# Level scores in three runs inside the next large product, and every engine's steps in a new order, on eight cores

## The edit

The scores of the five levels came out as one run of TensorE work after the transposes of M. Now M holds the transposes and the shortest level; the other four levels go out in two further runs, of two levels each, inside the large product that BESIDE names, after its third and sixth k-step where it has one tile, and after the sixth k-step of the first tile and the third of the second where it has two. The list of steps is replaced by a new one, and AHEAD moves single steps ahead of others on one engine alone, so that the engines no longer share one order. Among the moves: at the start the first weights and the constants are fetched before the token rows (XT), ScalarE rounds the first weights (W 0) before it squares the rows (XA 0), the second weights are fetched before the x columns, and the second round of turned probabilities and of weighing (PT, PV) is in other places between the scores (SC). Arithmetic and buffers are the same.

```diff
-    s = [("XT", 0), ("WD", 0), ("CD",), ("XC", 0), ("WD", 1), ("XA", 0), ("W", 0), ("X", 0), ("LB",), ("W", 1)]
-            s += [("F", 0, 0, 0), ("F", 0, 1, 0), ("XA", 1), ("FE", 0, 0, 0)]
-            s += input_steps(0, 0, [("X", 1), ("T", 0, 0, 0), ("FE", 0, 1, 0)])
-            s += [("F", 0, 0, j), ("T", 0, 1, j - 1), ("FE", 0, 0, j), ("XA", j + 1), ("F", 0, 1, j), ("S", 0, j - 1), ("T", 0, 0, j)]
...
-    s += [("W", 5), ("LE", 0, 0), ("LL", 0, 0), ("F", 1, 0, 0), ("FE", 1, 0, 0)] + input_steps(1, 0)
-    s += [("M", 0, 0), ("LA", 0, 1), ("T", 1, 0, 0), ("L", 0, 1), ("I", 1, 1, 0), ("F", 1, 1, 0), ("FE", 1, 1, 0), ("F", 1, 0, 1), ("T", 1, 1, 0), ("FE", 1, 0, 1), ("U", 0, 0)]
-    s += [("LE", 0, 1), ("LL", 0, 1), ("I", 1, 1, 1), ("O", 0, 0), ("S", 1, 0), ("IE", 1, 1), ("F", 1, 1, 1)]
-    s += [("T", 1, 0, 1), ("FE", 1, 1, 1), ("F", 1, 0, 2), ("M", 0, 1), ("T", 1, 1, 1), ("FE", 1, 0, 2), ("F", 1, 1, 2), ("U", 0, 1), ("S", 1, 1)]
-    s += [("LE", 1, 0), ("V", 0, 0), ("LL", 1, 0), ("V", 0, 1), ("W", 9), ("V", 0, 2), ("M", 1, 0), ("LA", 1, 1), ("L", 1, 1), ("V", 0, 3), ("U", 1, 0)]
-    s += [("LE", 1, 1), ("V", 0, 4), ("O", 1, 0), ("LL", 1, 1), ("V", 0, 5), ("WD", 10), ("W", 10), ("ZA", 0, 0), ("ZA", 0, 1), ("ZE", 0)]
-    s += [("WD", 11), ("M", 1, 1), ("KP", 0, 0, 0), ("U", 1, 1), ("KP", 0, 0, 1), ("O", 1, 1), ("RT",), ("K", 0, 0)]
...
+STEPS = [
+    ("WD", 0), ("CD",), ("W", 0), ("XT", 0), ("WD", 1), ("XC", 0), ("XA", 0), ("XT", 1), ("XC", 1), ("X", 0), ("W", 1), ("F", 0, 0, 0), ("F", 0, 1, 0), ("LB",), ("XT", 2), ("XA", 1),
+    ("I", 0, 0, 0), ("FE", 0, 0, 0), ("X", 1), ("XT", 3), ("T", 0, 0, 0), ("I", 0, 0, 1), ("XC", 2), ("XC", 3), ("XA", 2), ("F", 0, 0, 1), ("FE", 0, 1, 0), ("IE", 0, 0), ("F", 0, 1, 1),
+    ("T", 0, 1, 0), ("X", 2), ("FE", 0, 0, 1), ("I", 0, 1, 0), ("XA", 3), ("I", 0, 1, 1), ("T", 0, 0, 1), ("S", 0, 0), ("FE", 0, 1, 1), ("F", 0, 0, 2), ("IE", 0, 1), ("X", 3),
+    ("T", 0, 1, 1), ("F", 0, 1, 2), ("FE", 0, 0, 2), ("I", 0, 2, 0), ("T", 0, 0, 2), ("I", 0, 2, 1), ("FE", 0, 1, 2), ("S", 0, 1), ("F", 0, 0, 3), ("IE", 0, 2), ("F", 0, 1, 3), ("WD", 2),
...
+    ("F", 1, 0, 0), ("W", 5), ("XN",), ("S", 0, 2), ("LE", 0, 0), ("I", 1, 0, 0), ("LL", 0, 0), ("I", 1, 0, 1), ("IE", 1, 0), ("M", 0, 0), ("I", 1, 1, 0), ("FE", 1, 0, 0), ("LA", 0, 1),
+    ("T", 1, 0, 0), ("F", 1, 1, 0), ("F", 1, 0, 1), ("FE", 1, 1, 0), ("T", 1, 1, 0), ("U", 0, 0), ("F", 1, 1, 1), ("FE", 1, 0, 1), ("L", 0, 1), ("T", 1, 0, 1), ("I", 1, 1, 1), ("LE", 0, 1),
+    ("O", 0, 0), ("LL", 0, 1), ("S", 1, 0), ("F", 1, 0, 2), ("FE", 1, 1, 1), ("IE", 1, 1), ("M", 0, 1), ("F", 1, 1, 2), ("T", 1, 1, 1), ("I", 1, 2, 0), ("FE", 1, 0, 2), ("U", 0, 1),
+    ("T", 1, 0, 2), ("F", 1, 0, 3), ("FE", 1, 1, 2), ("I", 1, 2, 1), ("S", 1, 1), ("F", 1, 1, 3), ("IE", 1, 2), ("WD", 6), ("O", 0, 1), ("I", 1, 3, 0), ("W", 6), ("LA", 1, 0),
+    ("I", 1, 3, 1), ("WD", 7), ("W", 7), ("Q", 1), ("IE", 1, 3), ("WD", 8), ("T", 1, 1, 2), ("Z", 1), ("W", 8), ("V", 0, 0), ("L", 1, 0), ("WD", 9), ("LE", 1, 0), ("V", 0, 1), ("W", 9),
+    ("LL", 1, 0), ("V", 0, 2), ("M", 1, 0), ("V", 0, 3), ("LA", 1, 1), ("S", 1, 2), ("L", 1, 1), ("U", 1, 0), ("V", 0, 4), ("LE", 1, 1), ("V", 0, 5), ("WD", 10), ("O", 1, 0), ("LL", 1, 1),
+    ("ZA", 0, 0), ("W", 10), ("ZA", 0, 1), ("WD", 11), ("M", 1, 1), ("KP", 0, 0, 0), ("U", 1, 1), ("KP", 0, 0, 1), ("O", 1, 1), ("KP", 0, 1, 0), ("W", 11), ("RT",), ("KP", 0, 1, 1),
+    ("KP", 0, 2, 0), ("K", 0, 0), ("KP", 0, 2, 1), ("WD", 12), ("K", 0, 1), ("K", 0, 2), ("W", 12), ("WD", 13), ("KP", 1, 0, 0), ("W", 13), ("QA", 0), ("KP", 1, 0, 1), ("KP", 1, 1, 0),
+    ("ZE", 0), ("KP", 1, 1, 1), ("K", 1, 0), ("KP", 1, 2, 0), ("KP", 1, 2, 1), ("K", 1, 1), ("WD", 14), ("K", 1, 2), ("W", 14), ("QA", 1), ("V", 1, 0), ("WD", 15), ("V", 1, 1), ("V", 1, 2),
+    ("V", 1, 3), ("KL", 0), ("V", 1, 4), ("W", 15), ("V", 1, 5), ("WD", 16), ("MT",), ("SC", 0), ("ZA", 1, 0), ("SC", 1), ("EX", 0), ("ZA", 1, 1), ("WD", 17), ("EX", 1), ("W", 16, 0),
...
+    ("PV", 6, 4), ("NS", 12), ("PT", 7, 2), ("N", 13), ("PT", 7, 3), ("PV", 7, 0), ("N", 14), ("PT", 7, 4), ("PV", 7, 1), ("NS", 13), ("PV", 7, 2), ("PV", 7, 3), ("AO", 6), ("MA", 1),
+    ("N", 15), ("PV", 7, 4), ("NS", 14), ("NS", 15), ("Y", 0), ("MA", 2), ("AO", 7), ("W", 18), ("MA", 3), ("W", 19), ("Y", 1), ("Y", 2), ("Y", 3), ("E",),
+]
...
+AHEAD = {
+    "tensor": (
+        (("QA", 0), ("KP", 1, 0, 0)),
+    ),
+    "vector": (
...
+        (("XA", 2), ("T", 0, 0, 0)), (("XA", 1), ("LB",)), (("W", 1), ("X", 0)),
+    ),
...
+    "gpsimd": (
...
+}
...
+BESIDE = {("I", 1, 1, 0): (0, 0), ("F", 1, 1, 2): (0, 1), ("V", 0, 3): (1, 0), ("KP", 0, 0, 0): (1, 1)}
 F_PAST = [s for s in STEPS if s[0] == "F" and s[3] < PAST]
 KT_USES = [s for s in STEPS if s[0] in "TM"]
 ROPED = [s for s in STEPS if s[0] in ("K", "QA")]
...
             return S["xl_odd_done" if k % 2 else "xl_even_done"], KT // 2 * c + k // 2 + 1
-        def walk(handlers):
-            for step in STEPS:
+        def order_of(engine):
+
+            steps = list(STEPS)
+            for step, ahead_of in AHEAD.get(engine, ()):
+                steps.remove(step)
+                steps.insert(steps.index(ahead_of) if ahead_of else len(steps), step)
+            return steps
+
+        def walk(engine, handlers):
+            for step in order_of(engine):
                 if step[0] in handlers:
                     handlers[step[0]](*step[1:])
...
                 if k % PIECE == PIECE - 1 and k < KT - 1:
                     last.then_inc(S["w_spent"], 1)
-            def product(dst, lhs, rhs, new_group=None, last_use=False):
+            def levels_beside(step, k, tiles=1, tile=0):
+
+                at = (2, 5) if tiles == 1 else (5, KT + 2)
+                if step in BESIDE and tile * KT + k in at:
+                    pair = at.index(tile * KT + k)
+                    level_pair(*BESIDE[step], pair)
+
+            def product(dst, lhs, rhs, new_group=None, last_use=False, beside=None):
                 for k in range(KT):
                     w_wait(new_group, k)
...
                     last = nc.tensor.matmul(dst, a_lo, b_hi, start=False, stop=(k == KT - 1))
                     if last_use:
                         spent(last, k)
+                    if beside:
+                        levels_beside(beside[0], k, *beside[1:])
                 return last
             def products(dsts, lhs, rhs, group, last_use=False):
...
                             last.then_inc(S["f_mm"], 1)
                     if j == PAST and z == 1:
                         spent(last, k)
+                    levels_beside(("F", p, z, j), k)
             def turn_keys(p, z, j):
                 use = KT_USES.index(("T", p, z, j))
...
                     last = products(dsts, lambda i, k: state_tile(j, tiles[i], k), lambda i, k: w(k), 4 * p + 1 if j == 0 else None, j == PAST)
                 else:
                     for i, t in enumerate(tiles):
-                        last = product(dsts[i], lambda k: state_tile(j, t, k), w)
+                        last = product(dsts[i], lambda k: state_tile(j, t, k), w, beside=(("I", p, j, b), 2, i))
                 last.then_inc(S["i_mm"], 1)
             def states(p, j):
...
                 else:
                     pe.wait_ge(S["u_done"], 4 * KT)
-                def tile(ap, c):
-                    return ap[:, c * P:c * P + P]
-
                 for c in range(4):
-                    last = nc.tensor.transpose(bank[4][:, c * P:c * P + P], tile(k_level[128], c), ident[:, :])
+                    last = nc.tensor.transpose(bank[4][:, c * P:c * P + P], k_level[128][:, c * P:c * P + P], ident[:, :])
                 last.then_inc(S["kt_mm"], 1)
+                for c in range(4):
+                    nc.tensor.matmul(level_out(0)[:, c, :], kbase[:, c * P:c * P + P], qbase[:, c * NEAR:c * NEAR + NEAR], start=True, stop=True)
+
+            def level_pair(p, z, pair):
+
                 q_level = {8: q8, 16: q16, 32: q32, 64: q64}
-                for l in range(5):
+                for l in (2 * pair + 1, 2 * pair + 2):
+                    h = LEVELS[l - 1]
                     for c in range(4):
-                        queries_ = slice(c * NEAR, c * NEAR + NEAR)
-                        if l == 0:
-                            last = nc.tensor.matmul(level_out(0)[:, c, :], tile(kbase, c), qbase[:, queries_], start=True, stop=True)
-                        else:
-                            h = LEVELS[l - 1]
-                            dst = level_out(l)[:, c, :].rearrange("p (n h) -> p n h", h=h // 2)
-                            last = nc.tensor.matmul(dst, tile(k_level[h], c), later(q_level[h][:, queries_], h), start=True, stop=True)
-                last.then_inc(S["lev_mm"], 1)
+                        dst = level_out(l)[:, c, :].rearrange("p (n h) -> p n h", h=h // 2)
+                        last = nc.tensor.matmul(dst, k_level[h][:, c * P:c * P + P], later(q_level[h][:, c * NEAR:c * NEAR + NEAR], h),
```

(51 more changed lines are left out.)

## The program it belongs to

```python
D_MODEL, SEQ, HG_HEADS, HG_CHUNK, AT_HEADS = 1024, 2048, 4, 64, 8
def hgrn2_mixer(q, f_logit, i, lb):
    # S_t = diag(f_t) S_{t-1} + (1-f_t) outer i_t;  o_t = S_t^T q_t
...
        b = jnp.cumsum(gc, axis=2)
        o_inter = jnp.einsum('bhck,bhkv->bhcv', qc * jnp.exp(b), state)
        diff = b[:, :, :, None, :] - b[:, :, None, :, :]
        decay = jnp.exp(jnp.where(causal, diff, -jnp.inf))
        scores = jnp.einsum('bhtk,bhtsk,bhsk->bhts', qc, decay, kc)
        o_intra = jnp.einsum('bhts,bhsv->bhtv', scores, vc)
...
def reference(x, norm_w, w_in, hgrn_lb_logits, hg_norm_w, w_out, final_norm_w):
...
        u = rms_norm(h, norm_w[layer])
        proj = jnp.einsum('bsd,dc->bsc', u, w_in[layer].astype(jnp.float32))
        hg_q, hg_f, hg_i, hg_z, at_q, at_k, at_v, at_z = jnp.split(proj, split_points, axis=-1)
...
        o_hg = o_hg.reshape(B, S, HG_WIDTH) * jax.nn.silu(hg_z)
...
        for window, dilation in DILATED_PATTERNS:
            o_i, lse_i = dilated_window_attention(q, k, v, window, dilation)
...
        o_at = jnp.sum(mix_w * jnp.stack(outs, axis=0), axis=0)
        o_at = o_at.reshape(B, S, AT_WIDTH) * jax.nn.silu(at_z)
        mixed = jnp.concatenate([o_hg, o_at], axis=-1)
        y = jnp.einsum('bsc,cd->bsd', mixed, w_out[layer].astype(jnp.float32))
        h = h + y.astype(h.dtype)
    return rms_norm(h, final_norm_w).astype(x.dtype)
```

## Baseline

| | |
|---|---|
| median of 3 runs | 528.37 us (lowest 527.5) |
| the profiled execution's own time | 529.89 us |
| its span, slowest core (5) | 528.1 us; cores 519.5 to 528.1 |
| mean granted TensorE clock, core 4 (span 519.5 us) / core 5 (528.1 us) | 0.992 / 0.982 |
| busy: TensorE, VectorE, ScalarE, GpSimd | 493.8, 289.1, 196.6, 151.9 us |
| chain that ended last: TensorE / VectorE / ScalarE / DMA | 86% / 7% / 3% / 2% |
| TensorE's idle time before the first matmul of the norms (L551) | 21.2 us |
| TensorE's next waits: for xl, for kp, for gate, for Ab | 2.9, 1.4, 1.0, 0.8 us |

### Profiler output for the unedited kernel

One profiled execution on the slowest core, in us unless ns is written; L12 is line 12 of the kernel. 1 busy time (PEld: TensorE's weight loads), 2 busy tenths in 40 slices (PEclk: granted clock), 3 DMA queues, 4 the chain that ended last, 5 costly groups with the idle time before them and its releaser, 6 DMA issues.

```text
span 528.1 us, 8701 instructions; the slowest of 8 cores (519.5 to 528.1 us)
## 1 busy us (share of the span) xinstructions
PE 493.8 (94%) x3544; PEld 465.1 (88%) x3544; DVE 289.1 (55%) x593; ACT 196.6 (37%) x366; POOL 151.9 (29%) x146
## 2 busy tenths in 40 slices
PE   0199899999999999999999999999999998999995
PEld 0189798989999898899999998898999997999995
DVE  0667766641597276620185572186463146899914
ACT  3474737342512021212232230023221238777542
POOL 0563131324730000001543012044250301333481
PEclk9999999999997999999999798999999999999999
DMA  8978272013700000002550031255656997200412
GB/s 232 330 241 239 83 234 85 1 34 107 220 21 2 0 1 2 0 1 81 145 155 1 1 98 63 93 181 194 188 179 181 219 233 205 76 6 1 148 52 81
DMA packets 26807, 58.31 MB, mean 110 GB/s; under 512 B 3216, under 2 KB 4880, under 8 KB 26512
## 3 DMA queue, kind: packets, MB, share of 16 engines
q1 hardware_dynamic: 26768, 57.76, 36.3%
HBM read 47.52 MB, written 6.55 MB: 102 GB/s over the span
## 4 chain that ended last, share of the span: by engine, by line
PE 86%; DVE 7%; ACT 3%; DMA 2%; issue 1%; POOL 1%; SPq 0%; POOLq 0%; DVEq 0%; ACTq 0%
PE bank L518 13%; PE bank L519 12%; PE bank L520 12%; PE bank L572 5%; PE bank L574 5%; PE bank L573 5%; PE bank L763 3%; PE bank L782 3%; PE bank L659 3%; PE bank L534 3%; PE bank L533 3%; PE bank L532 3%; PE bank L795 3%; DMA xtok<-in_x_tok 2%; PE bank L614 2%; PE bank L824 1%
## 5 line engine op out<-in xcount | busy, mean ns | idle before, releaser
L1015 POOL TENSOR_TENSOR w_lo<-w_raw,w_hi 128x512 fp32r<-128x512 f32 x80 | 104.1, 1325 | 127.7 <-ACT w_hi L843 122.6
L518 PE MATMUL bank<-w_hi,xh 128*128 128x256 f32 x224 | 65.2, 291 | 0.0
L519 PE MATMUL bank<-w_lo,xh 128*128 128x256 f32 x224 | 64.3, 287 | 0.0
L520 PE MATMUL bank<-w_hi,xl 128*128 128x256 f32 x224 | 64.3, 287 | 0.0
L843 ACT CAST w_hi<-w_raw 128x512 fp32r<-128x512 f32 x80 | 46.6, 619 | 38.5 <-DMA w_raw<-in_w_all 38.2
L518 PEld LDWEIGHTS bank<-w_hi,xh 128*128 128x128 f32 x224 | 44.1, 197 | 0.2 <-issue 0.2
L519 PEld LDWEIGHTS bank<-w_lo,xh 128*128 128x128 f32 x224 | 44.1, 197 | 0.0
L520 PEld LDWEIGHTS bank<-w_hi,xl 128*128 128x128 f32 x224 | 43.9, 196 | 0.0
L572 PE MATMUL bank<-xh,w_hi 128*128 128x512 f32 x96 | 39.1, 407 | 2.9 <-POOL xl L1015 2.9
L573 PE MATMUL bank<-xl,w_hi 128*128 128x512 f32 x96 | 38.4, 400 | 0.0
L574 PE MATMUL bank<-xh,w_lo 128*128 128x512 f32 x96 | 38.4, 400 | 0.0
(11 more groups left out here) (224 smaller groups left out, 1422.4 us busy)
## 6 DMA issues: line engine op xcount, KB each, us to landing
w_raw<-in_w_all SPq DMA_DIRECT2D x80, 256.0 KB, 3.7
xtok<-in_x_tok SPq DMA_DIRECT2D x16, 512.0 KB, 9.0
x_raw<-in_x_cols SPq DMA_DIRECT2D x12, 512.0 KB, 12.0
ks<-keys SPq DMA_DIRECT2D x16, 336.0 KB, 10.6
keys<-turned SPq DMA_DIRECT2D x8, 512.0 KB, 4.4
b_raw<-in_x_cols SPq DMA_DIRECT2D x4, 512.0 KB, 10.3
qd<-turned SPq DMA_DIRECT2D x16, 128.0 KB, 2.7
tab<-in_rope SPq DMA_DIRECT2D x1, 1344.0 KB, 5.7
```

The costliest lines, as they stand in the source:

```text
L518: nc.tensor.matmul(dst, a_hi, b_hi, start=(k == 0), stop=False)
L519: nc.tensor.matmul(dst, a_hi, b_lo, start=False, stop=False)
L520: last = nc.tensor.matmul(dst, a_lo, b_hi, start=False, stop=(k == KT - 1))
L1015: return nc.gpsimd.tensor_tensor(dst, a, b, op)
```

## Timing with the edit

Change in run time: +0.31%.

The changed kernel takes 530.11 us (median of 11 executions), the kernel before 528.59 us (median of 11). The ratio is 1.0031, with a 95% interval of 1.0019 to 1.0043: slower by 0.3%. Both profiled executions have nearly the same spans, 519.5 to 528.1 us before and 523.0 to 527.7 us after, so the sum hides what moved.

| stage | before | after | difference |
|---|---|---|---|
| start of the execution to the first product (F) | 24.0 | 26.1 | +2.1 |
| first product to the turned readout (MT): all four level stages lie in it | 399.6 | 392.5 | -7.1 |
| MT to the output product (Y): the attention | 72.2 | 78.3 | +6.1 |
| output product to the end | 28.6 | 28.5 | -0.1 |
| span | 524.5 | 525.5 | +1.0 |

What follows compares the result with a forecast made beforehand. TensorE was taken to bound the kernel, working 493.8 of 528.1 us. From 528.4, 7 us for the clock, 1.5 for the start and 0.9 elsewhere came off: 519 us, 8 times in 10 between 514 and 526.

Steps and rivals of the forecast that it cites:

- The clock: Level stages: splitting the 4.14 us run of narrow matmuls prevents most of the half clock, 7 us back, 8.5 at most.
- the start: Before the first product: first weights ahead end an overlap, rows arrive later; net 1 to 2 us gained, 1.5 in the sum.
- The prediction's check: Whole kernel: core 4, at clock 0.992, already ends at 519.5 us, taken to support the sum of 519.
- The term of diag: Start: four small VectorE operations take 4.85 us beside GpSimd's rounding of the first weights; ending the overlap gains up to 4 us.
- The term of the rows: Start: token rows are fetched behind 1 MB more and behind the constants, costing some 3 us.
- Elsewhere the new orders can save perhaps 2 of the 7 us of waits, and may cost as much.: TensorE's waits outside the start and level stages: perhaps 2 us saved or as much lost; 0.9 us gained in the sum.
- strongest way to the other side: Clock falls anyway, rows 4 us later with diag contended, attention order adds 3 us: 535 us; over 2% slower, chance 0.04.

## Review

### Why the prediction was wrong

The prediction said 519 us, 1.8% faster, from 528.4; the kernel took 530.11 us, 0.3% slower than before.

**The main cause.** The clock came back as forecast, and a new stall in the attention took most of it away again, a later start the rest. The changed orders put two things ahead of what the attention needs first. SyncE fetches 2.7 MB of keys before it spreads the second half of the queries, and ScalarE rounds weight group 16 (the first weights of the output product) before it takes the turned readout out of the banks. Both then land about 10 us after their issue or release (queries 8.5 to 10.6 us in the median by core, 2.7 before; group 16 9.7 to 11.4 us by core). ScalarE stands, its part of the turned readout is late, VectorE takes the second scores behind it, and TensorE waits 4.8 to 6.5 us for its third scores. The attention, from the turned readout to the output product, took 78.3 us against 72.2. With both moves undone in the changed kernel, and nothing else, it took 72.6 us, and the kernel 524.96 us, 0.74% faster than the kernel before beside it (529.24 us; ratio 0.9926, 0.9904 to 0.9948). Of the 11.1 us between 519 and 530.11, about 7.0 are the attention (6.1 lost where 0.9 was to be gained) and 3.6 the start (2.1 lost where 1.5 was to be gained).

**Right: the clock, in cause and size.** The prediction said that the dense run of narrow level matmuls drops the clock, and that the split gives back 7 us, 8.5 at most. Windows of the changed kernel show 1.00 behind all level stages, and the stretch with these stages fell from 399.6 to 392.5 us on the mean of the eight cores, by 7.1 us. The half clock of before, 14.5 us on that mean, was worth 7.3. With the new orders kept and the levels in one run again, the half clock came back (13.6 us of it on the mean of cores 0 to 3, 14.5 before the change) and the stretch took 6.0 us longer. So it is the split that keeps the clock. The prediction's check, that core 4 already ended at 519.5 us at a clock of 0.992, was none for the whole sum: core 4 was the fastest core and the time goes by the slowest, and 2.5 of its 8.6 us ahead of core 5 came from an earlier first product (23.7 against 26.2 us).

**Not seen: the split needs the new order.** The split put alone into the old order also kept most of the clock (2.6 us at half against 14.5), but the stretch took 400.0 us against 399.6: the level results come later by the product they are spread over, and TensorE idles 4 to 7 us between 150 and 350 us of the run, against 0 to 2 before. That is 4.1 of the 6.0 us that the clock gave back; what took the rest stays open. The new orders alone were worth 1.5 us in this stretch, and both together 7.4 (cores 0 to 3). So the clock's gain reached the time only with the new orders. The prediction booked all of it to the split and the new orders at about zero; that its sum for this stretch came out right was in part luck, as the change held both.

**Wrong: the start.** The prediction expected 1 to 2 us gained; the first product began 2.1 us later on the mean of the eight cores. The term of diag (the small VectorE operations that TensorE first waits for) was right: 4.85 us became 0.88 (up to 4 us forecast). The term of the rows, which are now fetched behind the first weights and the constants, was too small: 3 us were forecast, and diag starts 5.2 us later on the mean of the cores (3.8 on core 5), so that the norms' matmuls begin 1.2 us later in spite of the faster diag. Left out was a third term, which stands in the diff: the second weights, 1 MB, are now fetched ahead of the x columns. From the norms' matmuls to the first product it takes 0.9 us more than before; on core 5 VectorE begins on the columns 1.4 us after the norms are there, released by the columns' fetch. With the start alone put back, the first product began 2.5 us earlier and the spans fell by 1.5 us. Diag took 4.85 us while GpSimd rounded weights for 4.92 us, and 0.88 us with GpSimd idle. The Trainium skill, SBUF — State Buffer, section SBUF: two separate sides, calls the pair of ports that some VectorE operations share with GpSimd an exclusive lock, which the one that starts first holds for its whole instruction. By that rule, the trace agrees: 4.85 us beside the rounding, 0.88 us without it.

**Wrong: "Elsewhere the new orders can save perhaps 2 of the 7 us of waits, and may cost as much."** This is the step that failed. The prediction booked all reordering outside the start and the level stages as 0.9 us gained, without a reason of its own, and the attention alone lost 6.1 us. Before the change TensorE waited there for only 1.7 us by name. A wait list of the kernel before tells what is late in the old order; it cannot tell what a new order makes late. The prediction's strongest way to the other side did name waits of the attention, 3 us of them, but with a chance of 4% for a loss of over 2%, and it named none of the engines' lists. What would have shown it: ScalarE's and SyncE's new lists read against each other. Group 16 can be fetched only once the last values' product has left its slot, just before the turned readout, and ScalarE's list in AHEAD puts its rounding of it ahead of that readout.

**The stall had a second price.** After 6.3 us without a matmul TensorE came back at half clock for about 7 us (windows of 0.66, 0.50, 0.50, 0.63), 3.4 us lost. On the mean of the eight cores TensorE's idle time in the attention rose from 1.9 to 6.0 us and the half clock cost 3.2 us. Together that is 7.3 us where the attention became 6.1 us longer; no run assigns the difference of 1.2 us. The Trainium skill, TensorE: Matmul & The Clock Gate, section HAM oscillation — how this bites in real kernels, describes a kernel that comes back from each wait for a transfer at the lower clock. By that, the trace agrees: 1.00 before the wait, 0.50 behind it.

**Two causes in a row hid each other.** With only the rounding of group 16 put back behind the readout, ScalarE stood at the same place for the queries, and of 6.1 us in the attention 3.7 us went (cores 0 to 3). With only the queries put back ahead of the keys, 4.6 us went and the kernel took 527.95 us; group 16 then landed after 4.3 to 8.5 us, and on five of eight cores some of the stall stayed. Over all executions the mean span of cores 0 to 3 was 525.5 us, 522.1 with either of the two put back and 520.5 with both. So neither is clearly the larger, and the order of the queue makes the wait for group 16 longer. The Trainium skill, DMA: Bandwidth & Descriptors, section Queues, rings and completion order, says that each DMA engine consumes a queue's descriptors in ring order. By that, the trace agrees: the same 128 KB copies land after 2.7 us with no keys ahead of them and after 8.5 to 10.6 us behind 2.7 MB of keys.

**Open.** The start was not put back together with the two others; alone it gave 1.5 us in the spans. The 6 us between the 524.96 us with both attention moves undone and the predicted 519 add up from the stages (mean of the eight cores): the first product came 2.7 us later than before where 1.5 us were to be gained (4.2 us), the attention took 0.4 us more where 0.9 us were to be gained elsewhere (1.3 us), the kernel before took 529.24 us beside it and not 528.4 (0.8 us), and the level stages gave back 7.4 us and not 7 (0.4 us the other way).

### What to carry to other kernels

When a change rewrites the order of several in-order engines, read each new list for what it puts ahead of the first step of the next stage, and for each such step ask when its transfer can be issued and how many bytes are queued ahead of it; the waits of the old trace don't show it. A gain in one stage is only half of a change of this kind: sum every stage that the diff reorders, and give the ones that you can't cost a wide range. Splitting a dense run of narrow matmuls between products kept TensorE's clock here (7 us), but its results come later, and without a new order for the engines behind it nothing of the gain reached the time.

### What the runs showed of the hardware

- Runs of narrow fp32 matmuls, each about 5.6 us with the transposes, put the clock from 2.4 to 1.2 GHz on three of four occasions on core 5, for 3 to 7 us. The same matmuls as runs of 1.3, 1.7 and 1.7 us with about 2 us of product between them (first stage) left it at 2.4 GHz on all eight cores.
- A queue with 2.7 MB ahead raised the landing of 128 KB copies from 2.7 us to 8.5 to 10.6 us (medians by core), and that of the 256 KB weight fetches behind them that ScalarE waited for to 9.7 to 11.4 us, while the DMA engines were busy throughout (share 0.9 and more from 410 to 435 us on core 5).
- Four VectorE operations of 128x128 took 0.88 us alone and 4.85 us beside GpSimd's rounding of weights (4.92 us).
